# Reordering the first normalisation, the bank waits of the input projection, and the operand splits at a stage boundary in a hybrid decoder step

## What was changed

It has three parts.

1. In the first norm, VectorE folds the squares of the third group (`fold_x(2)`) ahead of the three inversions and gate scalings, not between the second and the third.
2. In the front stage a block that reuses the banks of an `a_gate` block waits for VectorE's scaling, which reads the bank (`gate_scaled`), not for ScalarE's sigmoid behind it (`taken`). The other blocks wait as before.
3. At the end of the front stage only group 0 of the mixture is split in both halves, and of group 1 only the high part of the first half. The low part of that half, the second half of group 1 and both halves of group 2 are split in the output stage, in the order of the list `SPLITS`; the products of groups 1 and 2 there wait for them. The late gates run in the order of `LATE_GATE_ORDER`. The halves of group 2 are now chunks 0-3 and 4-7 (before: 0-1 and 2-7).

```diff
-        B_DONE = (1, 2, 2 + GROUPS, 2 + 2 * GROUPS)
+        B_DONE = (1, 2)
+        LATE_GATE_ORDER = ((2, 0), (3, 0), (2, 1), (2, 2), (3, 1), (3, 2))
...
-        def early_low(eng, g, part):
+        def early_low(eng, part):
             a, b = SHARES[part]
-            eng.wait_ge(early_hi, 2 * g + part + 1)
-            eng.tensor_tensor(c.lo[:, a:b, c.groups[g]], mix[:, a:b, c.groups[g]], c.hi[:, a:b, c.groups[g]].bitcast(F32), ALU.subtract)
+            eng.wait_ge(early_hi, part + 1)
+            eng.tensor_tensor(c.lo[:, a:b, c.groups[0]], mix[:, a:b, c.groups[0]], c.hi[:, a:b, c.groups[0]].bitcast(F32), ALU.subtract)
...
                 for g in range(GROUPS):
-                    if n >= FIRST_BLOCKS:
+                    what, i = CONV_SEQ[n - 2]
+                    if what == A_GATE:
+                        pe.wait_ge(gate_scaled, GROUPS * i + g + 1)
+                    else:
                         pe.wait_ge(taken, GROUPS * (n - 2) + g + 1)
...
-            def split_first(g):
-
+            def split_first(g, part):
+
+                a, b = SHARES[part]
                 act.wait_ge(done, GROUPS * (CONV_BLOCKS - 1) + g + 1)
-                act.wait_ge(silu_done, CC * (g + 1))
-                for a, b in SHARES:
-                    if b > CC:
-                        act.wait_ge(b_done, B_DONE[CC - 2] + g + 1)
-                    act.copy(c.hi[:, a:b, c.groups[g]], mix[:, a:b, c.groups[g]]).then_inc(early_hi, 1)
+                if part == 0:
+                    act.wait_ge(silu_done, CC * (g + 1))
+                else:
+                    act.wait_ge(b_done, B_DONE[-1] + LATE_GATE_ORDER.index((CC - 1, g)) + 1)
+                act.copy(c.hi[:, a:b, c.groups[g]], mix[:, a:b, c.groups[g]]).then_inc(early_hi, 1)
...
-            for g in (0, 1):
-                split_first(g)
+            split_first(0, 0)
+            split_first(0, 1)
+            split_first(1, 0)
...
-            for g in (0, 1):
-                early_low(pool, g, 0)
+            early_low(pool, 0)
...
+            fold_x(2)
             for g in range(GROUPS):
-                if g == 2:
-                    fold_x(2)
                 invert_x(g)
                 dve.wait_ge(x_rstd_set, g + 1)
                 scale_gate(0, g)
...
-            for g in range(GROUPS):
-                late_gate(2, g)
-            late_gate(3, 0)
-            early_low(dve, 0, 1)
-            late_gate(3, 1)
-            early_low(dve, 1, 1)
-            late_gate(3, 2)
+            for n, (i, g) in enumerate(LATE_GATE_ORDER):
+                if n == 4:
+                    early_low(dve, 1)
+                late_gate(i, g)
...
+    FIRST_OF = {G1: EARLY, G2: 2 * EARLY}
+    TILES_OF_G2 = FIRST_OF[G2]
+    SPLITS = [(G1, 0, CC), (G1, CC, DC), (G2, 0, CC), (G2, CC, DC)]
...
-                if (m, g) == (0, G2):
-                    pe.wait_ge(lo_pool, 1)
-                    pe.wait_ge(lo_dve, 1)
+                if m == 0 and g in FIRST_OF:
+                    pe.wait_ge(lo_pool, g)
+                    pe.wait_ge(lo_dve, g)
...
-            for a, b in ((0, POOL), (POOL, DC)):
-                act.copy(c.hi[:, a:b, c.groups[G2]], c.acc[:, a:b, c.groups[G2]]).then_inc(hi_set, 1)
+            for g, a, b in SPLITS[1:]:
+                act.copy(c.hi[:, a:b, c.groups[g]], c.acc[:, a:b, c.groups[g]]).then_inc(hi_set, 1)
...
-            pool.wait_ge(hi_set, 1)
-            pool.tensor_tensor(c.lo[:, 0:POOL, c.groups[G2]], c.acc[:, 0:POOL, c.groups[G2]], c.hi[:, 0:POOL, c.groups[G2]].bitcast(F32),
-                               ALU.subtract).then_inc(lo_pool, 1)
+            for n, (g, a, b) in enumerate(SPLITS):
+                if a == 0:
+                    if n:
+                        pool.wait_ge(hi_set, n)
+                    pool.tensor_tensor(c.lo[:, a:b, c.groups[g]], c.acc[:, a:b, c.groups[g]], c.hi[:, a:b, c.groups[g]].bitcast(F32),
+                                       ALU.subtract).then_inc(lo_pool, 1)
...
-            dve.wait_ge(hi_set, 2)
-            dve.tensor_tensor(c.lo[:, POOL:DC, c.groups[G2]], c.acc[:, POOL:DC, c.groups[G2]], c.hi[:, POOL:DC, c.groups[G2]].bitcast(F32),
-                              ALU.subtract).then_inc(lo_dve, 1)
+            for n, (g, a, b) in enumerate(SPLITS):
+                if a:
+                    dve.wait_ge(hi_set, n)
+                    dve.tensor_tensor(c.lo[:, a:b, c.groups[g]], c.acc[:, a:b, c.groups[g]], c.hi[:, a:b, c.groups[g]].bitcast(F32),
+                                      ALU.subtract).then_inc(lo_dve, 1)
```

More of the change, by code:

```diff
@@ L971, in out_stage @@
     FFN = DC
-    TILES_OF_G2 = 2 * EARLY
+    FIRST_OF = {G1: EARLY, G2: 2 * EARLY}
+    TILES_OF_G2 = FIRST_OF[G2]
+    SPLITS = [(G1, 0, CC), (G1, CC, DC), (G2, 0, CC), (G2, CC, DC)]
     with ExitStack() as ctx:
@@ L994, in out_stage @@
         block = ctx.enter_context(nc.Block())
-        POOL = Norm.POOL_SHARE
         @block.sync
@@ L1030, in take @@
                 act.wait_ge(done, n + 1)
-                if n == TILES_OF_G2:
-                    act.wait_ge(lo_pool, 1)
-                    act.wait_ge(lo_dve, 1)
+                if m == 0 and g in FIRST_OF:
+                    act.wait_ge(lo_pool, g)
+                    act.wait_ge(lo_dve, g)
                 act.copy(c.acc[:, m, c.groups[g]], ring[n % BANKS][:, 0:c.widths[g]]).then_inc(taken, 1)
```

## The computation

```python
def rmsnorm(x, g):
    return x * rsqrt(mean(x * x, -1) + RMS_EPS) * g

def conv_mixer(h, state_a, state_b, w_in, wa, ba, lng, lnb, wb, w_out):   # h = rmsnorm(x, gain)
    u = h @ w_in                                        # 1024 -> 5 x 512
    a_val, a_gate, b_gate, c_gate, b_in = split(u)
    glu = a_val * sigmoid(a_gate)
    a = silu(layernorm(causal_dwconv(concat(state_a, glu), wa) + ba, lng, lnb))   # 31 taps
    b = b_gate * causal_dwconv(concat(state_b, c_gate * b_in), wb)                # 3 taps
    return concat([a, b], -1) @ w_out                   # 1024 -> 1024
```

## The kernel as it stood

| What | Value |
| --- | --- |
| time, median of 3 runs | 1477.9 us (1476.83 to 1609.41) |
| the profiled execution, its own time | 1478.97 us |
| span of the profile (slowest core) | 1477.2 us |
| spans of the 8 cores | 1470.6 to 1477.2 us |
| mean granted TensorE clock, by core | 0.986 to 0.989 |
| busy share of the span | PE 96%, DVE 43%, ACT 26%, POOL 27% |

### Profiler output for the unedited kernel

How to read it: one execution, slowest core, us unless ns; L and a number is a source line. 1 busy time by engine, 2 the same in 40 slices (tenths; PEclk the granted TensorE clock), 3 DMA queues, 4 the chain that set the end, 5 groups by cost and what they waited for, 6 DMA issues and landing times. The chain is left out here.

```text
span 1477.2 us, 21412 instructions; the slowest of 8 cores (1470.6 to 1477.2 us)
## 1 busy us (share of the span) xinstructions
PE 1414.6 (96%) x9050; PEld 1358.2 (92%) x9050; DVE 637.4 (43%) x935; ACT 386.4 (26%) x615; POOL 404.7 (27%) x220
## 2 busy tenths in 40 slices
PE   6899999899889999999999999999999998989998
PEld 6899998899889999999999999999998876569998
DVE  6797997307753132332323131323326745313112
ACT  6244315233440202111121202021114533221001
POOL 0479953413330303031212303030331512000000
PEclk9899999999999999999999999999999999999999
DMA  7101120420210202020212112020210328018870
GB/s 198 52 29 33 44 63 24 142 87 1 72 44 29 72 20 81 16 72 28 59 29 58 44 43 72 20 81 16 72 43 17 111 81 284 4 61 284 303 294 16
DMA packets 80694, 114.39 MB, mean 77 GB/s; under 512 B 9108, under 2 KB 67352, under 8 KB 75608
## 3 DMA queue, kind: packets, MB, share of 16 engines
q1 hardware_dynamic: 80168, 107.78, 23.3%
q0 software_dynamic: 432, 5.24, 1.0%
HBM read 111.01 MB, written 1.99 MB: 76 GB/s over the span
## 5 line engine op out<-in xcount | busy, mean ns | idle before, releaser
L342 POOL TENSOR_TENSOR w_lo<-w_raw,w_hi 128x1024 fp32r<-128x1024 f32 x80 | 194.6, 2434 | 598.7 <-ACT w_hi L337 598.7
L65 PE MATMUL gate_bank<-operand_hi,w_hi 128*128 128x344 f32 (+1 forms) x560 | 180.3, 322 | 9.4 <-POOL operand_lo L269 3.5
L66 PE MATMUL gate_bank<-operand_lo,w_hi 128*128 128x344 f32 (+1 forms) x560 | 180.3, 322 | 0.0
L67 PE MATMUL gate_bank<-operand_hi,w_lo 128*128 128x344 f32 (+1 forms) x560 | 179.8, 321 | 0.0
L66 PE MATMUL up_bank<-operand_lo,w_hi 128*128 128x344 f32 (+1 forms) x536 | 171.3, 320 | 0.0
L65 PE MATMUL up_bank<-operand_hi,w_hi 128*128 128x344 f32 (+1 forms) x536 | 171.2, 319 | 0.0
L67 PE MATMUL up_bank<-operand_hi,w_lo 128*128 128x344 f32 (+1 forms) x536 | 170.9, 319 | 0.0
L1543 DVE TENSOR_TENSOR summed<-summed,down_bank 128x344 f32<-128x344 f32 (+1 forms) x224 | 114.5, 511 | 94.3 <-PE down_bank L67 94.3
L65 PE MATMUL proj<-operand_hi,w_hi 128*128 128x344 f32 (+1 forms) x432 | 140.6, 325 | 4.8 <-ACT gates L612 2.5
L66 PE MATMUL proj<-operand_lo,w_hi 128*128 128x344 f32 (+1 forms) x432 | 139.9, 324 | 0.0
L67 PE MATMUL proj<-operand_hi,w_lo 128*128 128x344 f32 (+1 forms) x432 | 139.5, 323 | 0.0
(11 more groups left out here) (385 smaller groups left out, 2941.1 us busy)
## 6 DMA issues: line engine op xcount, KB each, us to landing
w_raw<-in_conv_blocks SPq DMA_DIRECT2D x27, 512.0 KB, 5.6
w_raw<-in_w_ffn_gate SPq DMA_DIRECT2D x22, 512.0 KB, 4.7
w_raw<-in_w_ffn_up SPq DMA_DIRECT2D x22, 512.0 KB, 4.2
w_raw<-in_w_ffn_down SPq DMA_DIRECT2D x22, 512.0 KB, 3.6
w_gate<-in_own_gate_tiled SPq DMA_DIRECT2D x11, 1024.0 KB, 6.0
w_up<-in_own_up_tiled SPq DMA_DIRECT2D x11, 1024.0 KB, 8.8
w_down<-in_own_down_tiled SPq DMA_DIRECT2D x11, 1024.0 KB, 11.1
summed<-in_w_o_tiled SPq DMA_DIRECT2D x1, 4096.0 KB, 17.0
```

The costliest lines, as they stand in the source:

```text
L65: pe.matmul(out, w_hi(k), x_hi(k), start=(k == 0), stop=False)
L66: pe.matmul(out, w_hi(k), x_lo(k), start=False, stop=False)
L67: mm = pe.matmul(out, w_lo(k), x_hi(k), start=False, stop=(k == chunks - 1))
L342: pool.tensor_tensor(self.c.w_lo[s][:], self.c.raw[r][:], self.c.w_hi[s][:].bitcast(F32), ALU.subtract).then_inc(self.lo_set, 1)
```

## A guess before measuring

TensorE, busy for 96% of the span, was taken as the bound, so only closing its gaps gains: 2.6 + 4.6 + about 0.3 = 7.5 us off some 1477.5, giving 1470.0 us, range 1463.5 to 1475.0.

## On the chip

About level: a run takes 0.38% less time than it did.

The changed kernel takes 1470.2 us (median of 14 runs, 1468.68 to 1485.22) against 1477.4 us before (14 runs). The ratio is 0.9962 with a 95% interval of 0.9944 to 0.9979: 0.2% to 0.6% faster. The profiled execution took 1469.1 us; its core spans are 1463.2 to 1467.3 us (mean 1464.9, before 1474.4).

A forecast was written before the change was run, and what follows sets the result against it.

The forecast's parts named there:

- 0.3 from the clock: Last term of the sum: about 0.3 us, beside 0 to 2 us less lost to half clock after the shorter boundary gap.
- The lead handed back to GpSimd: Front stage: TensorE some 9.5 us ahead after the first norm, handed back in waits at blocks 8 to 12; about 2.6 left.
- a chain that gives way: Front stage: if GpSimd's chain gives way, up to 16 us go, 1461 us.
- How far GpSimd's chain moves: First norm: VectorE's third reciprocal starts near 44.05 instead of 46.64; its taps, gates and GpSimd's chain move only 2.6 us.
- Half clock behind block 12: Front stage: the half clock after TensorE's wait for low weights at block 12 stays; no size given.
- The front's term: First norm and front stage: about 2.6 us left of TensorE's lead.
- Boundary: Stage boundary: without group 1's split VectorE's last gate starts at about 268.15, not 272.77; the output stage opens 4.6 us earlier.
- the way to a slower kernel: Front and output stage: GpSimd waits bring longer half clock, moved splits delay low weights: 1480 us; slower by over 2%: 0.01.
- Clock behind the boundary: Start of the output stage: 0 to 2 us less lost to half clock after the shorter gap.

## Looking back

### Why the prediction was right in time and wrong in three of its terms

The prediction was 7.5 us off the time before: 2.6 at the front, 4.6 at the boundary, and 0.3 from the clock. Measured were 7.1 us by the medians. The profiled executions, in which every core had a mean clock of 0.986 or more, say more of the mechanism: the mean span of their cores fell by 9.5 us, of which 4.0 before the layer norm's first sum on TensorE (in block 17 of the front stage), 4.6 from there to the output stage, and 0.9 behind.

**Main cause.** Two gains make the time, each shown by running it alone. The boundary opens 4.6 us sooner, because VectorE's last gate no longer stands behind the split of the second group: from the layer norm's first sum to the output stage took 45.1 us with only the splits moved, against 49.7. The front ends some 4 us sooner, because VectorE folds the third group's squares first: with only the two edits of the front (the fold and the bank wait) the sum came 4.5 us earlier and the undisturbed runs took 1472.5 to 1474.5 us. TensorE's gain at the first norm is larger than that. It is handed back in waits for the low parts of the weights, which GpSimd makes.

**The lead handed back to GpSimd: right in kind.** It was said that TensorE gains some 9.5 us at the first norm, and that all but what GpSimd's chain moves returns in waits at blocks 8 to 12. At block 7, ahead of these waits, TensorE is 9.8 us ahead (mean start of the block 105.9 and 96.1 us). The trace shows waits at just these five blocks, each starting as the low weights are ready, with 6.3 to 8.0 us of waits against one of about 2.4. Taking three additions of 2.5 us off GpSimd (three taps moved to VectorE) let the sum start 8.1 us earlier and the time fall to 1461.2 us; the prediction gave 1461 us for a chain that gives way. The same edit without the change gave 4.3 us. And when the first block's bank was freed late again, 2.53 us of idle time came back at block 2, the waits for low weights shrank by as much or more, and the sum stayed at 218.3 us. So the part of the change that frees the bank by VectorE's scaling gains nothing up to that sum; whether the whole kernel is 1 to 1.5 us longer without it stays open.

**How far GpSimd's chain moves: mis-sized.** Forecast were 2.6 us, from the rows of one core. In the mean of the 8 cores the first reciprocal on VectorE came 2.1 us later (34.1 to 36.3 us), which is the price of folding first, the third came 5.5 us behind it in place of 11.1, and so started 3.4 us earlier. Block 12, which waits for GpSimd's low weights on every core in both kernels, started 3.7 us earlier (165.2 to 161.6 us).

**Half clock behind block 12: wrong.** The prediction had it that the half clock behind that wait stays, as if it stood there always. Before, all eight cores waited 2.3 to 2.4 us there, but the granted clock fell on three of them only, which lost 1.5 to 1.7 us of full-speed work each (on core 4, 0.46 x 3 + 0.08 x 4 = 1.7 us, 1.2 GHz for a while, then 2.4); on the other five it stayed at 1.00. In the changed kernel it fell there on one core. On four cores it fell behind block 11's wait of 2.6 to 2.7 us; there it cost nothing, for these four then waited only 0.9 to 1.1 us at block 12, and the others 2.4. In the mean of the cores the loss behind block 12 went from 0.6 to 0.2 us. The front's term is therefore 3.7 + 0.4 = 4.1 us, which fits the 4.0 and 4.5 measured. Why the clock falls on some cores and not on others behind the same wait stays open.

**Boundary: right to the tenth.** 4.6 us were forecast from the row of the last gate, and the gap fell from 6.32 to 1.69 us. The products of the second and third group never waited for their splits, and no core of the changed kernel waited for low weights in the output stage up to 350 us. So of the way to a slower kernel that was named, longer half clock in the front and late low weights in the output stage, the first was seen behind block 11, where it cost nothing, and the second not at all.

**Clock behind the boundary: mis-sized, and a wait behind it not seen.** Forecast were 0 to 2 us. Before, the first 4.6 us of the output stage ran at 0.50 (1.2 GHz), which with the rise behind it costs about 2.4 us: its first 14 products took 55.2 us in the mean, and with no half clock and no wait (five cores of the changed kernel with x loaded behind block 5) they took 52.7 to 52.9 us. All of that came back. But 0 to 2.4 us, in the mean 1.3, went into a new wait at the eighth product, so that the 14 products took 54.5 us and 0.7 us were left: ScalarE empties no bank until it has rounded weight block 5, and that block stood behind the 4.2 MB of x in the DMA queue, 15.9 to 18.4 us of waiting by core. Before, ScalarE waited 15.4 to 17.2 us for the same block, but the late start of the stage's products hid it: ScalarE's first copies started at 296.5 us on core 0 and at 300.6 us on core 1, while TensorE began the eighth product at 299.6 and 301.6 us. With x loaded behind block 5 the wait was gone on every core and the kernel took 1467.3 us. The Trainium skill, "DMA: Bandwidth & Descriptors", section "Queues, rings and completion order", says that each DMA engine consumes the descriptors of a queue in ring order; the trace agrees, since moving the one load behind the other cut the wait from 18.42 to 6.47 us.

**The range.** That the time lay within 0.3 us of the forecast is in part luck: errors met. In the mean of the profiled cores the gain was 2 us larger than forecast. But the time is that of the slowest core, and the cores lie further apart now: over undisturbed runs the slowest was 1.7 us above the mean of the cores before (24 runs) and 3.3 us after (9 runs). And 5 of the 14 runs were 4 us or more longer, which moved the median from 1469.4 to 1470.2 us. Why the cores spread is not shown; the wait at the eighth product, 0 to 2.4 us by core, is one part that differs between them.

### What to carry to other kernels

When the bottleneck engine is given a lead early in a stage, look for the helper that feeds it every block and was busy without a break: the lead lasts only as far as that helper's slack, and the next gain is there (three additions moved to another engine were worth 8 us of core span here). After a gap is closed, read what stood just behind it with 1 or 2 us to spare, above all a copy that waits in program order behind a load. Count a half-clock stretch only if no later wait takes it up, and look at every core before counting it: what one core shows behind a wait of 2 to 3 us, the next may not.

### What the hardware showed

- No wait of TensorE of 0.3 to 1.7 us in the front or at the boundary was followed by the half clock (1.00 in the next stretch), and the 6.3 us gap was, on all eight cores. In between it differs by core behind nearly the same wait: 2.3 to 2.4 us at block 12 of the kernel before, 3 cores of 8; 2.6 to 2.8 us at block 11 of the changed kernel, 4 of 8; 2.4 us at its block 12, 1 of 4; 2.0 to 2.4 us at its eighth product of the output stage, none of 4 (1.00 from 290 to 295 us, core 0). The shortest wait with the half clock behind it was 1.9 us (at block 11, with the bank freed late again). So the length of the wait alone does not decide it. The Trainium skill, "TensorE: Matmul & The Clock Gate", section "HAM oscillation — how this bites in real kernels", describes such returns to the lower clock when products wait for data between blocks; the 6.3 us gap agrees on every core, the shorter waits on some cores only.
- A third level was seen: with only the splits at the boundary moved, the granted clock of core 0 fell to 0.81 between 272 and 274 us, some 6 us behind the first product of the output stage (267.4 us), and was still there from 400 to 420 us, as these stretches show in part; core 1 did the same. Cores 2 and 3 of the same die stayed at 0.992 and 0.991 in the mean.

```profile
274.00:284.00 10.00, 10.00 (x59) 10.00 (x58) 2.38 (x1) 1.99 (x2) 9.29 (x4) 0.81 0.97 278
284.00:330.00 46.00, 46.00 (x259) 45.48 (x258) 3.95 (x3) 12.93 (x21) 7.11 (x3) 0.81 0.30 92
330.00:400.00 70.00, 66.76 (x360) 63.46 (x359) 46.37 (x52) 29.85 (x36) 23.86 (x8) 0.81 0.15 38
```

  The Trainium skill, "TensorE: Matmul & The Clock Gate", section "Part 1: The HAM clock gate (the "warmup" mystery)", tells of a peak-current limit that takes a whole die to 13/16 of the clock, 1.95 GHz, once three of its cores run dense matmuls. The level agrees (0.81); that two cores fell and two of the same die did not differs from it, and the measurement decides. The first 14 products of the output stage took 58.6 us on these two cores against 53.3 to 54.4 on the others. Whether the change makes such stretches more frequent stays open: some core had a mean clock below 0.98 in 5 of 14 runs of the changed kernel, in 5 of 10 with only the splits moved, in 3 of 18 and 4 of 13 of the kernel before, and in none of the 4 with three additions taken off GpSimd.
